# Two tiles of the output stage begun inside the first stage, and the last convolution group moved ahead of the third head pair, in a two-layer retention and convolution backbone

## The chip, the cores and the metric

The kernel runs on one core of a Trainium2 chip. The metric is the device time of one execution in microseconds (us), the median of the runs. Times in the text are us unless they are marked ns. TensorE is PE in the rows (PEld its weight loads), VectorE DVE, ScalarE ACT, GpSimd POOL, and SyncE, which only issues DMAs here, SP.

## What is computed

Two layers run over 256 context rows and 1024 latent rows of width 1024, in float32. Cut to the part that the change touches, a layer is

```python
p = modulate(x, sh1, sc1) @ w_in[l]                      # 1024 -> 3072: q, k, v, g, a, b
q, k = apply_rope(q), apply_rope(k) * DK ** -0.5         # 8 heads of 64
o = retention(q, k, v) forward + backward                # chunks of 128 rows, a state carried between chunks
ret = silu(g) * (group_norm(o) * gn_w + gn_b)            # 512 channels, per head
u = depthwise_conv31(a * sigmoid(b)) + conv_b            # 512 channels along the rows
conv = silu(layer_norm(u) * cln_w + cln_b)
x = layer_norm(ALPHA * x + g1 * (concat(ret, conv) @ w_out[l]))
x = layer_norm(ALPHA * x + g2 * (relu(modulate(x, sh2, sc2) @ w1) ** 2 @ w2))
```

The first layer does this for context and latent rows (10 tiles of 128 rows), the second for the latent rows alone (8 tiles; of the context it needs k and v).

## The kernel before

A float32 product is made of three passes over operands that are split into a high and a low part (`three_passes`, lines 598 to 600). Each weight unit (128x1024) is fetched to `raw`, its high part is copied by ScalarE (`split_high`, line 578) and its low part is subtracted by GpSimd (`split_low`, line 594).

**First stage of a layer.** `mix_in_plan(layer)` writes one list of entries, the plan, and every engine walks that one list in its order and does its own part of each entry. The list is made in turns: turn n begins with `("proj", n)`, one projection step of 24 matmuls. The order of the steps is the table `GROUPS`: an "AB" group is the convolution's two halves for 128 channels (up to 512 rows a step), a "Q" group is one pair of heads, one tile of rows a step. The last pair (`IN_HALVES`) is taken in two sweeps, first k and v (`K` steps), then q and g (`G` steps), whose matmuls are half as wide. A turn then has, one each where they are due:

- `load`: the split of a weight unit (lines 578 and 594);
- `evac`: ScalarE copies a step's result out of PSUM and GpSimd turns q and k by the rotary angles and scales v by the decays (lines 1464 to 1478); for "A" steps VectorE makes the gated product (line 1646);
- `post`: TensorE transposes the turned q and k and forms the tile's state update (lines 1018 and 1021);
- `scan`: once all tiles of a pair have their updates, VectorE runs the state over the chunks, 18 dependent small operations (line 1675);
- `scores` and `values`: per row block of a pair, TensorE's score matmul (line 1032), VectorE's mask (line 1683), TensorE's value matmuls (lines 1046 and 1047) and VectorE's sum (lines 1694 to 1702). ScalarE lays out q and the state for them (lines 1304 and 1314);
- `taps`: some of the 31 multiply-adds of the depthwise convolution on VectorE (line 1725);
- `ada`: in the first layer, a piece of a later modulation product (lines 682 and 1573).

Results leave through DRAM: gates by line 810, retention rows by line 815, convolution columns by line 838.

**Output stage.** Per tile j of 128 rows: SP loads retention rows (line 787), convolution columns (line 791) and gates (line 795) back. VectorE subtracts the heads' means (`centre`, lines 1746 to 1748) and takes the convolution's statistics, ScalarE squares (line 1340), VectorE forms the variance (`variance`), GpSimd raises it to the power -1/2 (line 1501), VectorE scales (`scale_heads`, line 1776), GpSimd applies weight, bias and gate in three operations (lines 1489 to 1494). TensorE transposes the convolution columns (line 1071) and then the finished 1024-wide tile (line 1080), ScalarE and VectorE split that into high and low parts (lines 1329, 1334 and 1759), and TensorE projects it (line 1087, 24 matmuls). The stage is a pipeline over the tiles: TensorE turns convolution columns of tile st, the mixed rows of tile st-2 and projects tile st-3. SP starts it once the last entry of the plan is done: ahead of the loop over tiles 2 and on stand these waits, so that tile 2's rows are fetched only when every retention row has been stored:

```python
for par in range(2):
    sp.wait_ge(S["g_st"][par], s0["g_st"] + 16 * (n * PAIRS // 2))
    sp.wait_ge(S["o_st"][par], s0["o_st"] + 16 * (n * PAIRS // 2))
```

Behind the output stage come the first layer norm and the MLP, which the change does not touch but for the PSUM banks that they use.

## Time and profile before

| | us |
|---|---|
| median of 3 runs | 2915.35 (2913.56 to 2917.58) |
| the profiled execution, its own time | 2916.22 |
| its span | 2914.4 |
| TensorE busy | 2728.8 (94% of the span) |
| VectorE busy | 1949.5 (67%) |
| GpSimd busy | 1081.9 (37%) |
| ScalarE busy | 718.8 (25%) |
| mean granted TensorE clock | 0.966 of full |

The first stage of the first layer ends at about 498 us of the span and its output stage starts projecting at about 536; in the second layer these are about 2024 and 2057. The rows from the trace stand in a section below. A timeline row is: start, duration from the first to the last of the merged instructions, engine, line, operation, what it writes and reads, its size and count, and in brackets how long the engine stood idle before it and on whom it waited. A window row gives for each engine the busy time in that stretch (and the number of instructions), then the granted TensorE clock (1.00 is 2.4 GHz, 0.50 is 1.2 GHz), the share of the DMA engines and GB/s.

### The profile page before, as it was taken

To read this page: it belongs to the slowest core of one execution; us is meant where nothing else is said; L and a number is where in the kernel's file an instruction comes from. 1 tells how busy PE (TensorE), PEld (TensorE's weight loads), DVE (VectorE), ACT (ScalarE), POOL (GpSimd) and SP (SyncE) were. 2 spreads that over 40 slices of the span, in tenths; PEclk is the share of its full clock that TensorE was granted. 3 is DMA by queue.
4 is the path that set the end of the run, shared out by engine and by line. 5 is a ranking of instruction groups with operands and counts; after the bars stand their busy time and mean duration, and the time that the engine had idled before them with its cause. 6 is when DMAs were issued, how large, how long until landed. Compare 5 with 4: busy or idle time off the path is not lost.

```text
span 2914.4 us, 37990 instructions
## 1 busy us (share of the span) xinstructions
PE 2728.8 (94%) x13644; PEld 2246.2 (77%) x13644; DVE 1949.5 (67%) x3295; ACT 718.8 (25%) x1490; POOL 1081.9 (37%) x1081
## 2 busy tenths in 40 slices
PE   6999999797999999999999699998788999999996
PEld 4777787576888888888887478788677888888885
DVE  4789658856776776677678789647755454454456
ACT  3233343434111101111111423344523111111111
POOL 1344454753111111111112545554763323323325
PEclk9999999898999999999999799999899999999998
DMA  8322232621222222222220212112521111111111
GB/s 246 93 89 68 88 100 69 183 76 51 66 73 72 72 72 72 72 76 75 66 44 22 100 49 62 48 58 62 154 75 45 52 43 50 50 43 50 50 43 65
DMA packets 246657, 214.68 MB, mean 74 GB/s; under 512 B 60384, under 2 KB 203280, under 8 KB 246544
## 3 DMA queue, kind: packets, MB, share of 16 engines
q1 hardware_dynamic: 149488, 120.94, 13.8%
q10 hardware_dynamic: 97056, 92.29, 10.3%
q8 instruction: 64, 1.05, 0.2%
q14 instruction: 49, 0.40, 0.0%
HBM read 190.56 MB, written 22.63 MB: 73 GB/s over the span
## 4 chain that ended last, share of the span: by engine, by line
PE 80%; DVE 11%; POOL 3%; DMA 2%; issue 1%; ACT 1%; SPq 1%; ACTq 0%; POOLq 0%; DVEq 0%
PE bank L598 14%; PE bank L600 14%; PE bank L599 14%; PE bank L1114 9%; PE bank L1115 9%; PE bank L1116 9%; DVE bank L1725 2%; PE bank L976 1%; PE bank L682 1%; PE bank L978 1%; PE bank L977 1%; DVE work L1675 1%; PE bank L1047 1%; PE bank L1021 1%; PE bank L1046 1%
## 5 line engine op out<-in xcount | busy, mean ns | idle before, releaser
L1550 POOL TENSOR_TENSOR w_lo<-raw,w_hi 128x1024 fp32r<-128x1024 f32 x120 | 288.2, 2402 | 1125.1 <-ACT w_hi L1381 1125.1
L1114 PE MATMUL bank<-x_hl,w_hi 128*128 128x512 f32 (+1 forms) x1280 | 475.2, 371 | 0.0
L1820 DVE TENSOR_TENSOR work<-work 128x512 f32<-128x512 f32 (+1 forms) x160 | 157.8, 987 | 471.6 <-ACT work L1369 470.7
L1115 PE MATMUL bank<-x_hl,w_hi 128*128 128x512 f32 (+1 forms) x1280 | 473.3, 370 | 0.0
L1116 PE MATMUL bank<-x_hl,w_lo 128*128 128x512 f32 (+1 forms) x1280 | 472.7, 369 | 0.0
L1844 DVE TENSOR_TENSOR work<-work,bank 128x512 f32<-128x512 f32 x576 | 389.7, 685 | 122.5 <-PE bank L600 111.6
L598 PE MATMUL bank<-w_hi,h_hi 128*128 128x512 f32 x1152 | 450.7, 391 | 7.4 <-DVE work L1844 5.4
L599 PE MATMUL bank<-w_lo,h_hi 128*128 128x512 f32 x1152 | 448.9, 390 | 0.0
L600 PE MATMUL bank<-w_hi,h_lo 128*128 128x512 f32 x1152 | 448.9, 390 | 0.0
L1725 DVE SCALAR_TENSOR_TENSOR bank<-work,bank 128x512 f32<-128x512 f32 (+1 forms) x580 | 406.9, 702 | 18.5
L1381 ACT ACTIVATE w_hi<-raw 128x1024 fp32r<-128x1024 f32 x120 | 126.8, 1059 | 775.2 <-PE bank L600 584.0
L1114 PEld LDWEIGHTS bank<-x_hl,w_hi 128*128 128x128 f32 x1280 | 243.1, 190 | 45.3 <-ACT work L1369 5.2
L1116 PEld LDWEIGHTS bank<-x_hl,w_lo 128*128 128x128 f32 x1280 | 242.7, 190 | 40.5
L1115 PEld LDWEIGHTS bank<-x_hl,w_hi 128*128 128x128 f32 x1280 | 242.9, 190 | 39.8
L598 PEld LDWEIGHTS bank<-w_hi,h_hi 128*128 128x128 f32 x1152 | 216.6, 188 | 59.1 <-DVE work L1844 9.1
L600 PEld LDWEIGHTS bank<-w_hi,h_lo 128*128 128x128 f32 x1152 | 216.5, 188 | 45.1
L599 PEld LDWEIGHTS bank<-w_lo,h_hi 128*128 128x128 f32 x1152 | 216.7, 188 | 44.5
L598 PE MATMUL bank<-w_hi,x_hl 128*128 128x512 f32 (+1 forms) x608 | 230.4, 379 | 0.0
L1842 DVE TENSOR_TENSOR bank<-bank,work 128x512 f32<-128x512 f32 x320 | 221.4, 692 | 0.2
L599 PE MATMUL bank<-w_lo,x_hl 128*128 128x512 f32 (+1 forms) x608 | 219.5, 361 | 0.0
L600 PE MATMUL bank<-w_hi,x_hl 128*128 128x512 f32 (+1 forms) x608 | 219.4, 361 | 0.0
L1369 ACT ACTIVATE work<-bank 128x512 f32<-128x512 f32 (+1 forms) x160 | 88.6, 554 | 528.5 <-PE bank L1116 526.8
(141 smaller groups left out, 4462.4 us busy)
## 6 DMA issues: line engine op xcount, KB each, us to landing
raw<-in_w_ff ACTq DMA_DIRECT2D x128, 512.0 KB
work<-in_w_ada SPq DMA_DIRECT2D x48, 512.0 KB
plain_words<-in_w_ada ACTq DMA_DIRECT2D x64, 256.0 KB
raw<-in_w_in SPq DMA_DIRECT2D x60, 256.0 KB
plain_words<-in_w_ada SPq DMA_DIRECT2D x16, 512.0 KB, 12.0
raw<-in_w_out SPq DMA_DIRECT2D x10, 512.0 KB
gate_rows<-work SPq DMA_DIRECT2D x72, 64.0 KB, 1.6
retention_rows<-work SPq DMA_DIRECT2D x72, 64.0 KB, 1.6
```

Source lines behind the costliest of these rows:

```text
L598: nc.tensor.matmul(out_ps, hi, whi, start=first, stop=False)
L599: nc.tensor.matmul(out_ps, hi, wlo, start=False, stop=False)
L600: return nc.tensor.matmul(out_ps, lo, whi, start=False, stop=last)
L1114: nc.tensor.matmul(o, slot(mlp_slot(l, f), 0)[:, wc], x_hi[:, k, cols], start=k == 0, stop=False)
L1115: nc.tensor.matmul(o, slot(mlp_slot(l, f), 0)[:, wc], x_lo[:, k, cols], start=False, stop=False)
L1116: mm = nc.tensor.matmul(o, slot(mlp_slot(l, f), 1)[:, wc], x_hi[:, k, cols], start=False, stop=k == KT - 1)
L1381: nc.scalar.activation(slot(mlp_slot(l, sl), 0), raw[:, un % 2, :], ACT.Copy).then_inc(w_high, 1)
L1550: nc.gpsimd.tensor_tensor(slot(mlp_slot(l, sl), 1), raw[:, un % 2, :], slot(mlp_slot(l, sl), 0).bitcast(F32), ALU.subtract).then_inc(w_rea ...
L1725: nc.vector.scalar_tensor_tensor(into, taps_in, wcol, acc_ps, ALU.mult, ALU.add).then_inc(S["conv_op"], 1)
L1820: nc.vector.tensor_tensor(a32, a32, a32, ALU.mult).then_inc(S["h_sq"], 1)
L1842: nc.vector.tensor_tensor(gated, gated, gate2[:, cond_of(t), hc], ALU.mult).then_inc(S["y_gated"], 1)
L1844: nc.vector.tensor_tensor(X[:, t, hc], X[:, t, hc], gated, ALU.add).then_inc(S["y_read"], 1)
```

## The change

It has two parts, both in the plan, and what they need elsewhere.

- `GROUPS`: the last convolution group ("AB", 3) now stands ahead of the third head pair ("Q", 2). The pair's ten steps and the convolution's taps of that group so run side by side, and the K steps of the fourth pair now follow the ten Q steps directly.
- `EARLY = 2`: tiles 0 and 1 of the output stage are taken up as entries of the plan. New entries are `cv_load`, `cvt`, `cnorm` (load, transpose and normalise the convolution columns), `o_load`, `gn_cent`, `gn_var`, `gn_scale`, `mixtr` (the retention rows up to the split of the finished tile). Their inputs are placed in rows of X that are free at that time (`early_piece`). The projection of tiles 0 and 1 and everything of tiles 2 and on stays behind the plan, and the waits for all stored retention rows ahead of tile 2 stay.
- PSUM banks are dealt out anew (`ps_scores`, `ps_values`, `ps_cvt`, `ps_z`, `ps_m`, `tr_bank`): only the last three of the late scores and values use other banks, where before the late ones did.

```diff
-GROUPS = [("AB", 0), ("AB", 1), ("Q", 0), ("AB", 2), ("Q", 1), ("Q", 2), ("AB", 3), ("Q", 3)]
+GROUPS = [("AB", 0), ("AB", 1), ("Q", 0), ("AB", 2), ("Q", 1), ("AB", 3), ("Q", 2), ("Q", 3)]
 IN_HALVES = (3,)
 UNIT_OF = {group: sum(2 if kind == "AB" else 4 for kind, _ in GROUPS[:i]) for i, group in enumerate(GROUPS)}
 PROJ_BANKS = 3
+EARLY = 2
...
+        plan += [entry for due, entry in hoisted if due <= n]
+        hoisted = [(due, entry) for due, entry in hoisted if due > n]
+        if taps_left and not taps and any(a[0] == "taps" and a[1] == 3 for a in plan):
+            taps_left = False
+            hoisted += [(n + 2, ("cv_load", 0)), (n + 2, ("cv_load", 1)), (n + 4, ("cvt", 0)), (n + 5, ("cnorm", 0)),
+                      (n + 5, ("cvt", 1)), (n + 6, ("cnorm", 1))][:4 if layer else 6]
+        if layer and ("scan", PAIRS - 1) in plan and not second:
+            second = True
+            hoisted += [(n + 1, ("cvt", 1)), (n + 2, ("cnorm", 1))]
+        for j in range(EARLY):
+            if (PAIRS - 1, tiles[j]) in valued - valued_before:
+                hoisted += [(n + i, (name, j)) for i, name in ((0, "o_load"), (2, "gn_cent"), (3, "gn_var"), (4, "gn_scale"), (6, "mixtr"))]
         n += 1
...
         def ps_scores(r, late):
 
-            return (banks[r % 2] if late else banks[5])[:, 0:2 * P]
+            return banks[(5, 0)[late % 2]][:, 0:2 * P]
 
         def ps_values(r, late):
-            return banks[2 + r % 2] if late else banks[6]
+            return banks[(6, 1)[late % 2]]
+
+        def ps_cvt(j):
+            return (banks[3] if j < EARLY else banks[j % 2])[:, :]
         ps_conv, ps_ada = banks[3], banks[7]
+        ps_z, ps_m = (banks[2], banks[4]), (banks[3], banks[7])
 
...
-                        if r in (first_rows, first_rows + 1):
-                            j = r - first_rows
-                            if j == 0:
-                                sp.wait_ge(S["conv_op"], s0["conv_op"] + 4 * TAPS * R)
-                                sp.wait_ge(S["cv_st"], s0["cv_st"] + 64)
-                            sp.wait_ge(S["o_st"][j], s0["o_st"] + 16 * (n * (PAIRS - 1) // 2 + 1))
-                            o_rows_of(j)
+                    if a[0] == "cv_load":
+                        j = a[1]
+                        sp.wait_ge(S["conv_op"], s0["conv_op"] + 4 * TAPS * R)
+                        sp.wait_ge(S["cv_st"], s0["cv_st"] + 64)
+                        cv_rows_of(j)
+                    if a[0] == "o_load":
+                        j = a[1]
+                        r = n * (PAIRS - 1) + j
+                        sp.wait_ge(S["o_st"][r % 2], s0["o_st"] + 16 * (r // 2 + 1))
+                        o_rows_of(j)
+                        sp.wait_ge(S["g_st"][r % 2], s0["g_st"] + 16 * (r // 2 + 1))
+                        sp.wait_ge(S["cvt_done"], s0["cvt_done"] + EARLY)
...
-                for j in range(2, n):
-                    sp.wait_ge(S["cvt_done"], s0["cvt_done"] + j - 1)
+                for j in range(EARLY, n):
+                    if l == 0 and j == EARLY:
+                        sp.wait_ge(S["gn_var"], s0["gn_var"] + EARLY)
+                    if l == 0 and j == EARLY + 1:
+                        sp.wait_ge(S["mix_a"], s0["mix_a"] + 1)
+                    if j >= EARLY + 2:
+                        sp.wait_ge(S["gn_cent"], s0["gn_cent"] + j - 1)
                     o_rows_of(j)
-                    cv_rows_of(j)
...
+                def turn_mix(j):
+
+                    pe.wait_ge(S["mix_a"], s0["mix_a"] + j + 1)
+                    pe.wait_ge(S["cnorm"], s0["cnorm"] + max(j + 1, EARLY))
+                    if j:
+                        pe.wait_ge(S["mix_lo"], s0["mix_lo"] + j)
+                    elif l == 0:
+                        pe.wait_ge(ada_row, ADA_OWN[-1] + 1)
+                    for k in range(KT):
+                        mm = nc.tensor.transpose(ps_m[k // 4][:, (k % 4) * P:(k % 4 + 1) * P], X[:, T[j], k * P:(k + 1) * P], ident)
+                    mm.then_inc(S["mixtr_done"], 1)
+
+                def project_mix(j):
+
+                    pe.wait_ge(S["mix_lo"], s0["mix_lo"] + j + 1)
+                    if j == 0:
+                        pe.wait_ge(S["evac_q"], s0["evac_q"] + n * PAIRS)
+                        pe.wait_ge(S["post_evac"], s0["post_evac"] + counted["turned"][-1])
+                        pe.wait_ge(S["u_evac"], s0["u_evac"] + NT * PAIRS)
+                    if j >= 2:
+                        pe.wait_ge(S["z_read"], s0["z_read"] + j - 1)
+                    project(pe, l, IN_UNITS, T[j], ps_z[j % 2][:, :], j == 0, j == n - 1, S["z_done"])
 
                 if l:
...
+                turn_conv(EARLY)
+                project_mix(0)
+                for st in range(EARLY + 1, n + 3):
...
+                    elif a[0] == "cvt":
+                        turn_conv(a[1])
+                    elif a[0] == "mixtr":
+                        turn_mix(a[1])
...
+                    elif a[0] == "gn_scale":
+                        silu_gate(a[1])
+                    elif a[0] == "mixtr":
+                        mix_high(a[1])
...
                         split_low(pool, l, a[1])
+                    elif a[0] == "cvt":
+                        conv_power(a[1])
+                    elif a[0] == "gn_var":
+                        heads_power(a[1])
+                    elif a[0] == "gn_scale":
+                        heads_affine(a[1])
...
-                    if st in (1, 2):
-                        split_low(pool, l, IN_UNITS + 3 + st)
...
+                    if st in (EARLY, EARLY + 1):
+                        split_low(pool, l, IN_UNITS + 4 - EARLY + st)
...
+                    elif a[0] == "cvt":
+                        conv_stats(a[1])
+                    elif a[0] == "cnorm":
+                        conv_shift(a[1])
+                    elif a[0] == "gn_cent":
+                        centre(a[1])
+                    elif a[0] == "gn_var":
+                        variance(a[1])
+                    elif a[0] == "gn_scale":
+                        scale_heads(a[1])
+                    elif a[0] == "mixtr":
+                        low_part(a[1])
```

In the program itself the change shows at three places of the first layer. On the change's side the lines are numbered anew: 1132 and 1133 are the value matmuls (before 1046, 1047), 1119 the scores (1032), 1105 the transposes of a `post` (1018), 1054 the transposes of a finished mixed tile (1080), 1042 those of convolution columns (1071).

TensorE, from the last projection step to the first transposes of the output stage, before:

```order
L1046 MATMUL bank<-work 128x64 x2
L1047 MATMUL bank<-work 128x256
L1032 MATMUL bank<-work 128x256
L1018 MATMUL bank<-work 128x128
L1032 MATMUL bank<-work 128x256
L1046 MATMUL bank<-work 128x64 x2
L1047 MATMUL bank<-work 128x256
L1018 MATMUL bank<-work 128x128
L1032 MATMUL bank<-work 128x256
```

and with the change, from the same place (two more sets of value matmuls follow, then the columns of tile 2, line 1042):

```order
L1119 MATMUL bank<-work 128x256
L1132 MATMUL bank<-work 128x64 x2
L1133 MATMUL bank<-work 128x256
L1105 MATMUL bank<-work 128x128
L1054 MATMUL bank<-work 128x128 x8
L1119 MATMUL bank<-work 128x256
L1132 MATMUL bank<-work 128x64 x2
L1133 MATMUL bank<-work 128x256
L1054 MATMUL bank<-work 128x128 x8
L1119 MATMUL bank<-work 128x256
```

Before, the transposes of mixed tiles stand behind all scores and values; now the two tiles' transposes stand between them. Each engine walks the same list, so ScalarE's split of mixed tile 0 likewise stands ahead of its layouts of q and state for the next row.

GpSimd in the last two turns of that stage with the change (1588 to 1592 turn q of one tile, before 1464 to 1468; 632 is the split of a weight unit, before 594; 1551 to 1556 are weight, bias and gate of a tile, before 1489 to 1494; 1543 is the power, before 1501):

```order
L1592 TENSOR_TENSOR work<-work 128x64
L1551 TENSOR_TENSOR work<-work 128x512
L1553 TENSOR_TENSOR work<-work 128x512
L1556 TENSOR_TENSOR work<-work 128x512
L1543 TENSOR_TENSOR work<-work 128x8
L632 TENSOR_TENSOR w_lo<-raw,w_hi 128x1024 x2
L1588 TENSOR_TENSOR work<-work 128x64
L1589 TENSOR_TENSOR work<-work 128x64
L1588 TENSOR_TENSOR work<-work 128x64
L1589 TENSOR_TENSOR work<-work 128x64
L1591 TENSOR_TENSOR work<-work 128x64
L1592 TENSOR_TENSOR work<-work 128x64
```

Before, lines 1551 to 1543 of these were not there: the last tile's rotation stood behind the two splits alone. Tile 1's three operations (1551 to 1556) follow next.

VectorE where the third pair ends and the fourth begins, with the change (1855 is the scan, 1905 taps, 1863 the mask of the scores, 1874 to 1882 the sums of the values):

```order
L1850 MEMSET work 128x64
L1851 MEMSET work 128x64
L1855 SCALAR_TENSOR_TENSOR work<-work 128x64 x18
L1905 SCALAR_TENSOR_TENSOR bank<-work,bank 128x256 x7
L1863 TENSOR_TENSOR work<-bank,work 128x256
L1905 SCALAR_TENSOR_TENSOR bank<-work,bank 128x256 x7
L1874 TENSOR_TENSOR work<-bank,work 128x128
L1877 SCALAR_TENSOR_TENSOR work<-bank,work 128x64 x2
L1882 TENSOR_TENSOR work<-bank,work 128x128
L1863 TENSOR_TENSOR work<-bank,work 128x256
```

Before, this scan had no taps behind it (those of channels 0 to 383 were done, those of the last 128 not yet begun), and the steps around it were the six of the last convolution group. Now seven taps stand between the scan and the first scores' mask, and seven behind it.

## Rows read from the trace of the kernel before

**Rows 1.** Chain that ended last, share of the span by engine.

```profile
PE 80%; DVE 11%; POOL 3%; DMA 2%; issue 1%; ACT 1%; SPq 1%; ACTq 0%; POOLq 0%; DVEq 0%
```

**Rows 2.** Windows: third pair of layer 0, then both boundaries of the stages.

```profile
340.00:400.00 60.00, 59.73 (x312) 47.73 (x311) 15.03 (x56) 23.15 (x70) 29.21 (x46) 1.00 0.32 95
...
500.00:536.00 36.00, 15.74 (x56) 12.23 (x57) 27.19 (x62) 14.15 (x29) 21.45 (x21) 0.54 0.66 203
...
2027.00:2058.00 31.00, 14.72 (x56) 10.51 (x57) 23.14 (x52) 13.65 (x28) 19.49 (x21) 0.58 0.66 197
```

**Rows 3.** Timeline of PE, boundary of layer 0.

```profile
497.47 0.28 PE L600 MATMUL bank<-h_hi,x_hl 128*128 128x256 f32 x1
...
513.34 1.08 PE L1071 MATMUL bank<-work 128*128 128x128 f32 x4 [1.42 <-DVE work L1702]
...
535.71 0.78 PE L598 MATMUL bank<-w_hi,x_hl 128*128 128x512 f32 x1
...
543.20 0.47 PE L598 MATMUL bank<-w_hi,x_hl 128*128 128x512 f32 x1
```

**Rows 4.** Timeline of PE, boundary of layer 1.

```profile
2023.68 0.28 PE L600 MATMUL bank<-h_hi,x_hl 128*128 128x256 f32 x1
...
2057.44 0.78 PE L598 MATMUL bank<-w_hi,x_hl 128*128 128x512 f32 x1
...
2065.93 0.48 PE L598 MATMUL bank<-w_hi,x_hl 128*128 128x512 f32 x1
```

**Rows 5.** Whom PE waited for, 440 to 500 and 1990 to 2024: total, times, longest.

```profile
PE bank L1046 <- DVE work L1683: 2.3, 4, 0.9
...
PE bank L1046 <- DVE work L1683: 2.7, 1, 2.7
```

**Rows 6.** Timeline of DVE: scans, seven taps of 256, a mask.

```profile
298.28 6.98 DVE L1675 SCALAR_TENSOR_TENSOR work<-work 128x64 f32<-128x64 f32 x18
...
310.58 0.42 DVE L1683 TENSOR_TENSOR work<-bank,work 128x256 f32<-128x256 f32 x1
...
458.00 4.08 DVE L1675 SCALAR_TENSOR_TENSOR work<-work 128x64 f32<-128x64 f32 x18
...
483.25 3.63 DVE L1725 SCALAR_TENSOR_TENSOR bank<-work,bank 128x256 f32<-128x256 f32 x7
...
1856.05 8.48 DVE L1675 SCALAR_TENSOR_TENSOR work<-work 128x64 f32<-128x64 f32 x18
```

**Rows 7.** Line 1675 from 290 to 306: its durations in ns.

```profile
L1675 DVE SCALAR_TENSOR_TENSOR work<-work x18: 268/272/2422, 298.3 to 305.0; 128x64 f32<-128x64 f32 x18
```

**Rows 8.** Timeline of PE where a pair begins, layers 0 and 1.

```profile
311.05 0.66 PE L1046 MATMUL bank<-work 128*128 128x64 f32 x4 [1.79 <-DVE work L1683]
...
1853.38 0.44 PE L1018 MATMUL bank<-work 128*128 128x128 f32 x2 [1.76 <-POOL work L1468]
...
1858.85 0.59 PE L1032 MATMUL bank<-work 128*128 128x256 f32 x2
...
1867.96 0.81 PE L1046 MATMUL bank<-work 128*128 128x64 f32 x4 [2.08 <-DVE work L1683]
```

**Rows 9.** Timeline of POOL: two splits, a rotation's end, power, weight operation.

```profile
496.83 4.67 POOL L594 TENSOR_TENSOR w_lo<-raw,w_hi 128x1024 fp32r<-128x1024 f32 x2 [1.69 <-ACT w_hi L578]
...
503.01 0.35 POOL L1468 TENSOR_TENSOR work<-work 128x64 f32<-128x64 f32 x1
...
516.50 1.65 POOL L1501 TENSOR_TENSOR work<-work 128x8 f32<-128x8 f32 x1 [0.24 <-DVE work L1768]
...
528.64 1.28 POOL L1489 TENSOR_TENSOR work<-work 128x512 f32<-128x512 f32 x1 [0.70 <-DVE work L1776]
```

**Rows 10.** Timeline of ACT: first half of the split of a mixed tile.

```profile
525.58 1.48 ACT L1329 ACTIVATE bank<-bank,work 128x128 f32<-128x128 f32 x4 [1.74 <-PE bank L1080]
```

**Rows 11.** DMA issues by line: size, median us to landing.

```profile
work<-retention_rows SPq DMA_DIRECT2D x18, 256.0 KB, 4.2
```

**Rows 12.** Timeline of SP: tile 2's retention rows.

```profile
517.94 0.32 SPq L787 DMA_DIRECT2D work<-retention_rows  x1
```

More of the change, by code:

```diff
@@ L149, in freed_early @@
         return since < n or (since == n and in_pair)
-    while n < len(steps) or posts or len(valued) < PAIRS * len(tiles) or pieces or finished or stored:
+    while n < len(steps) or posts or len(valued) < PAIRS * len(tiles) or pieces or finished or stored or hoisted:
+        valued_before = set(valued)
         if n < len(steps):
@@ new lines, in low_part @@
+                def low_part(j):
+                    dve.wait_ge(S["mix_hi"], s0["mix_hi"] + j + 1)
+                    cols = slice(T[j] * P, (T[j] + 1) * P)
+                    for half in range(2):
+                        last = nc.vector.tensor_tensor(x_lo[:, 4 * half:4 * half + 4, cols], ps_m[half][:, :].rearrange("p (a b) -> p a b", b=P),
+                                                       x_hi[:, 4 * half:4 * half + 4, cols].bitcast(F32), ALU.subtract)
+                    last.then_inc(S["mix_lo"], 1)
@@ L1778, in _ @@
-                centre(0)
-                variance(0)
-                scale_heads(0)
-                for st in range(1, n + 4):
+                for st in range(EARLY, n + 4):
                     if st >= 4:
```

302 lines of the change are left out of this document (160 added, 142 removed).

## The prediction

> **What bounds the kernel.** I read the chain of waits first: TensorE carries 80% of it, VectorE 11% [rows 1]. So a change pays where TensorE stands still or runs at the lower clock. The windows show where: at the boundary of layer 0 it is busy 15.7 of 36 us, at that of layer 1 14.7 of 31, at a mean granted clock of 0.54 and 0.58, against 59.7 of 60 at 1.00 within the third pair, where VectorE has work for only 15 of the 60 [rows 2]. The timeline gives the boundary's length. Call E the end of the last projection step of the first stage: 497.6 in layer 0, 2023.9 in layer 1. Tile 0's projection starts at E+38.1 and tile 1's at E+45.6; in layer 1 at E+33.5 and E+42.0 [rows 3, 4].
>
> **What must be weighed.** The change brings tile 0's projection forward. But TensorE's queue has tile 2's transposes ahead of tile 1's projection, and tile 2's retention rows are still fetched only after the last row is stored. So I count to tile 1's projection, and then ask how far the shift lasts. The sums below are against the profiled execution, 2916.2 (0.9 above the median of 2915.35).
>
> **The order of the groups, layer 0.**
> - The third pair now has taps beside it. A Q turn of 7 taps is what the second pair had; VectorE was idle for three quarters of this stretch [rows 2]. Cost 0, covered by TensorE's own steps.
> - Third pair to fourth: the K step that follows is half as long. The same sequence (Q step, two splits of weights on GpSimd ahead of a rotation, short step) exists in layer 1: TensorE waits 1.76 on GpSimd there, and from there to the next scores are 1858.85 - 1853.38 = 5.5 for a post and a short step, where they take 4.0 at the full clock; the clock is at its lower level (0.50) for part of it [rows 8]. 1.8 + 1.5 = **+3.3.** Bounds: 0 (in layer 0 that pair used to be followed by a long step, and no wait was seen) and 4.
> - The third pair's scan has seven taps behind it and then the first scores' mask. From the end of the post: 1.0 to the scan, 7.0 scan, 3.6 taps, 0.4 mask = 12.0 [rows 6]. TensorE has two half-length steps in that time: 4.7 (at the low clock) + 3.2 and 1.2 of small work = 9.1. Idle 3.0, and 1.3 for the lower clock after it: **+4.3.** Bounds: 0 (scan of 4.1, as at 458) and 6 (scan of 8.5, as at 1856) [rows 6].
> - Waits that go: the second pair's 1.79 shrinks to 1.0, with six taps behind its scan where seven were [rows 8]; the four waits on masks behind taps in the G steps, 2.3, go with the taps [rows 5]. **-3.1.**
> - Moved in front of E: transposes of two tiles' columns, 0.65 each, **+1.3**; moved behind E: one row of scores and values, **-1.5** (the fourth pair's rows start a turn later).
>
> E of layer 0 moves by +4.3.
>
> **The scan's price** rests on a behaviour that the trace shows: of the 18 dependent operations the usual one takes 272 ns, the longest 2422 ns [rows 7], about the length of one split on GpSimd (4.67 for two) [rows 9]. Two splits beside the scan make 4.1 into 7.0. The Trainium skill, "SBUF — State Buffer", section "SBUF: two separate sides", says that a VectorE operation with two SBUF inputs and a GpSimd operation take turns on one shared port pair, each for its whole instruction; the 2422 ns operation agrees. Had the two engines not shared it, the idle of 3.0 would be 0.1 and layer 0 some 4 better. The new scan again has the fourth pair's last two weight splits beside it, so I take 7.0.
>
> **The tail, layer 0.** GpSimd sets it. Its prices: rotation 1.9 (501.5 to 503.36), power 1.65, weight, bias and gate 3 x 1.3 = 4.0, split 2.35 [rows 9]. The order there is now rotation, tile 0's three operations, tile 1's power, two splits, the last rotation, tile 1's three. Tile 0's three need the scaled heads, at E-1.0; then E+3.0, 4.7, 9.3, and the last rotation is done at E+11.3 (before: E+5.8). TensorE's post waits for it, then: transposes of tile 0 (2.0 at the low clock) to 13.6; ScalarE's split of it, 1.48 + 1.1 [rows 10], to 16.3; only then ScalarE lays out q for row 8, so scores 17.0 and values 18.8; transposes of tile 1 to 20.8, its split to 23.5; scores of row 9 at 24.2, the last values by 27.0, the last sum at E+28.3 (before: about E+15.5, ahead of 513.34 [rows 3]). Tile 0 is projected at **E+28.1**, ten earlier.
> Tile 2: store seen to land 2.0 later, 30.3; load 4.2 [rows 11], 34.5; means, column statistics and variance on VectorE 3.7, 38.2; power 39.9; a split that stands ahead, 42.3; three operations 46.3; transposes, **tile 1's projection at E+48.9** (before E+45.6): +3.3. Tile 3 costs GpSimd 2.2 + 2.35 + 4.0 = 8.6 against TensorE's turn of 7.5 to 8.5 between two projections [rows 3, 4], and tile 4 6.2, so the shift falls to 1.8 and then **+1.2**, where TensorE is the bound again. Bounds -3 (store and load as fast as an idle queue allows: 1.6 and 2.5) and +4 (the store's landing as slow as before, when 4.8 passed to the issue of tile 2's load [rows 12]). I stand near the middle, since the six loads that crowded that queue are now earlier.
>
> Layer 0: 4.3 + 1.2 = **+5.5**.
>
> **Layer 1.** The wait of 1.76 stands at one pair's start instead of another's. Of the two waits behind scans, 2.08 and 2.7 [rows 5, 8], each with 1.4 for the clock, the first becomes 0.9 + 0.5 (long steps cover it), the second goes with the taps, and the third pair's scan, of 8.5 without taps, gives 1.8 + 1.4. Sum -3.0, and +1.3 for the columns: E moves by -1.7. Tail: rotation done at E+7.2 (splits ahead of tile 0's operations here), tile 0's operations 11.2, transposes 13.3, split 16.0, last values 17.9, last sum E+19.1. Tile 0 is projected at E+21.0. Tile 2's rows at 25.5, its operations 37.3, tile 1's projection at **E+39.2** (before E+42.0): -2.8; nothing in the next tiles takes that back (-2.9). Layer 1: **-4.6**. Bounds -10 and 0.
>
> **Sum**: +5.5 - 4.6 = +0.9, 2917.1 against this execution and 2916 against the median. Most of the 10 to 12.5 us by which tile 0 comes earlier are lost in the wait for tile 2.
>
> **Rivals.**
> 1. *The gain holds.* If tile 1's projection is not kept by tile 2's chain, layer 0 gives 4.3 - 10 and layer 1 -1.7 - 12.5, together -20: 2895. For it: the rows' windows have that much idle. Against: the two waits on stored rows stand, and TensorE's order puts the transposes of tile 2 first. 0.08.
> 2. *Layer 0's new waits don't come.* If rotation and splits are ready when the short K steps end, 7.6 less: 2908; with the chain of tile 2 also 2 to 3 shorter in each layer, 2903. For: on the old boundary of layer 0 nothing waited. Against: the steps were twice as long. 0.25.
> 3. *Slower.* VectorE becomes the bound in the K steps of layer 0. A turn of seven taps, mask and sum is 3.6 + 0.4 + 1.1 = 5.1, TensorE's turn 4.1 to 4.9. It decides if the scan takes 8.5: then 1.5 more at the first mask, 0.7 in each of three turns, and a lower clock twice, 3.0: 6.6 in all; 2923. With the slow bound of the tail 2926. 0.22.
> 4. *Nearly nothing*, my forecast, with the two layers of opposite sign: 0.45.
>
> That the change does not do what it says is excluded by the order of the program: both tiles' transposes stand ahead of the last scores.
>
> **Numbers.** A measurement of this kernel can tell about 0.2%, 5.8 us, from no change; so "same" is 2909.5 to 2921.2. Rivals 1 and most of 2 are faster, most of 3 slower, and of 4 a tenth on each side: faster 0.33, same 0.42, slower 0.25. The range 2902 to 2927 leaves out rival 1 and the ends of 2 and 3. The likeliest case alone has 2910 to 2922.
>
> **What would show it.** In the profile after: tile 0's projection 8 to 13 us earlier, counted from E, in both layers, followed by a new stop of TensorE of about 10 until tile 2's transposes; a wait on GpSimd and one on the mask at the start of the fourth pair of layer 0; the last rotation of layer 0 behind tile 0's three operations; no waits on masks in the G steps. If the stop behind tile 0's projection is under 4, rival 1 is right and I am wrong; if the waits at the fourth pair are missing, rival 2.

## The result, and the profile after

| | before | after |
|---|---|---|
| median, 5 runs each | 2914.81 (2912.92 to 2917.58) | 2931.36 (2930.89 to 2932.87) |
| the profiled execution, its span | 2914.4 | 2929.0 |
| its own time | 2916.22 | 2930.89 |

The changed kernel is slower: the ratio is 1.0057, with a 95% interval of 1.0046 to 1.0068. The prediction was 2916, with 2902 to 2927 as its range; the result lies above that range.

The chain that ended last, by engine, after the change. The shares are those of [rows 1] within two points:

```profile
PE 80%; DVE 9%; POOL 4%; DMA 2%; issue 2%; ACT 1%; SPq 1%; POOLq 0%; ACTq 0%; DVEq 0%
```

The windows that answer to [rows 2]: the same 60 us in layer 0, then from the end of the last projection step (E) to one or two us ahead of tile 0's projection, in both layers:

```profile
340.00:400.00 60.00, 60.00 (x307) 47.89 (x306) 56.77 (x96) 19.52 (x69) 29.65 (x58) 1.00 0.20 61
508.50:536.00 27.50, 14.48 (x57) 11.49 (x57) 10.50 (x25) 12.36 (x36) 13.67 (x14) 0.65 0.22 67
2035.00:2058.00 23.00, 12.09 (x41) 9.21 (x42) 8.02 (x22) 12.48 (x30) 16.39 (x16) 0.66 0.27 81
```

VectorE's taps now fill the third pair (56.8 of 60 busy, before 15.0) and TensorE does not wait there. At the boundaries TensorE stands still for about half of the time, as before.

The timeline of TensorE, layer 0, with the rows that answer to [rows 3]: the stage's first transposes of a post, the last step's last matmul, the projections of tiles 0 and 1, and the first transposes behind the output stage:

```profile
129.60 0.38 PE L1105 MATMUL bank<-work 128*128 128x128 f32 x2
...
508.23 0.28 PE L638 MATMUL bank<-h_hi,x_hl 128*128 128x256 f32 x1
...
536.96 0.59 PE L636 MATMUL bank<-w_hi,x_hl 128*128 128x512 f32 x1
...
557.67 0.78 PE L636 MATMUL bank<-w_hi,x_hl 128*128 128x512 f32 x1
...
656.05 0.38 PE L994 MATMUL bank<-work 128*128 128x128 f32 x2
```

and layer 1, which answers to [rows 4]: last matmul of E, tiles 0 and 1, end of the output stage:

```profile
2034.46 0.28 PE L638 MATMUL bank<-h_hi,x_hl 128*128 128x256 f32 x1
...
2059.94 0.48 PE L636 MATMUL bank<-w_hi,x_hl 128*128 128x512 f32 x1
...
2079.34 0.78 PE L636 MATMUL bank<-w_hi,x_hl 128*128 128x512 f32 x1
...
2173.60 0.27 PE L994 MATMUL bank<-work 128*128 128x128 f32 x1
```

From such rows I take four lengths for every kernel below: each layer's first stage (from its first transposes of a post to E) and its output stage (from E to the first transposes behind it). One execution differs from the next by up to about 1.5 in one of them. What lies ahead of layer 0's first post is in none of the four: it took 129.6 in the profiles of before and after and up to 133.0 in the others, so the four lengths need not add up to the difference of two medians. Each ratio is to runs of the kernel before made beside it, which is why I give gains as differences of ratios, against both measurements of the changed kernel (1.0057 and 1.0049).

| us | stage 1, layer 0 | output, layer 0 | stage 1, layer 1 | output, layer 1 | median | ratio to before (95%) |
|---|---|---|---|---|---|---|
| before | 368.2 | 143.5 | 302.7 | 134.3 | 2914.81 | |
| after | 378.9 | 147.5 | 300.5 | 138.9 | 2931.36 | 1.0057 (1.0046 to 1.0068) |
| after_again | 378.3 | 146.5 | 300.0 | 138.9 | 2930.08 | 1.0049 (1.0034 to 1.0065) |
| groups_only | 371.3 | 144.7 | 299.5 | 136.1 | 2917.72 | 1.0006 (0.9996 to 1.0016) |
| retention_late | 374.2 | 152.4 | 302.1 | 145.2 | 2938.25 | 1.0078 (1.0063 to 1.0093) |
| square_later | 374.5 | 147.5 | 298.6 | 134.1 | 2925.11 | 1.0027 (1.0015 to 1.0038) |
| mixtr_late | 379.1 | 139.7 | 301.7 | 136.7 | 2926.63 | 1.0035 (1.0023 to 1.0046) |
| splits_behind | 378.5 | 142.6 | 299.7 | 135.7 | 2926.76 | 1.0040 (1.0025 to 1.0054) |
| load23 | 378.2 | 143.3 | 302.1 | 136.3 | 2926.71 | 1.0039 (1.0025 to 1.0053) |
| proj1_first | 376.8 | 150.2 | 303.0 | 138.8 | 2935.71 | 1.0065 (1.0048 to 1.0082) |
| taps_held | 373.5 | 147.4 | 301.4 | 138.5 | 2928.93 | 1.0047 (1.0031 to 1.0063) |
| scan_free | 373.9 | 147.5 | 297.6 | 138.7 | 2924.38 | 1.0031 (1.0020 to 1.0042) |
| mix_load23 | 379.2 | 138.9 | 302.0 | 134.6 | 2922.49 | 1.0022 (1.0013 to 1.0032) |
| full5 | 372.6 | 135.2 | 301.3 | 134.2 | 2911.24 | 0.9990 (0.9980 to 0.9999) |
| full6 | 374.6 | 136.4 | 302.2 | 131.1 | 2909.72 | 0.9981 (0.9972 to 0.9990) |
| full7 | 370.9 | 135.4 | 299.7 | 130.8 | 2903.55 | 0.9963 (0.9949 to 0.9977) |
| full8 | 369.4 | 134.7 | 297.9 | 130.8 | 2898.83 | 0.9940 (0.9926 to 0.9953) |
| plain_best | 365.6 | 145.5 | 294.9 | 135.2 | 2905.02 | 0.9963 (0.9950 to 0.9977) |
| before_splits | 368.2 | 141.9 | 303.2 | 135.0 | 2916.89 | 1.0006 (0.9996 to 1.0015) |

The first two rows say where the time went: layer 0 lost 10.7 in the first stage and 4.1 in the output stage; layer 1 gained 2.2 and lost 4.6. These sum to +17.2, the spans differ by 14.6. Most of the other -2.6 lies ahead of layer 1's first post, and at least 1.5 of it is not the change's: in the profile of before one projection step there took 7.3 where 5.8 is usual.

**Where TensorE waits now.** Its timeline at the fourth pair, at the early transposes of columns and in the G steps of layer 0:

```profile
404.25 0.44 PE L1105 MATMUL bank<-work 128*128 128x128 f32 x2 [1.76 <-POOL work L1592]
...
417.28 1.11 PE L1132 MATMUL bank<-work 128*128 128x64 f32 x4 [4.86 <-DVE work L1863]
...
458.77 0.63 PE L1042 MATMUL bank<-work 128*128 128x128 f32 x4 [1.73 <-ACT work L1310]
...
496.18 0.63 PE L1132 MATMUL bank<-work 128*128 128x64 f32 x4 [0.89 <-issue]
...
502.39 0.63 PE L1132 MATMUL bank<-work 128*128 128x64 f32 x4 [1.69 <-issue]
```

The first two I had forecast, the last three not. (Two more waits that I had not forecast, 0.85 and 0.46 on ScalarE ahead of the transposes of a post, stand between the third and the fourth.) The profile names no engine for the last two, but ScalarE's timeline has the answer. These are its rows around them, and around the start of the late rows of layer 1, where TensorE waits 3.57:

```profile
494.93 0.63 ACT L1298 ACTIVATE work<-work 128x512 f32<-128x512 f32 x1 [2.20 <-DVE work L1765]
495.47 0.61 ACT L1426 ACTIVATE work<-work 64x128 f32<-64x128 f32 x2
...
501.14 0.63 ACT L1298 ACTIVATE work<-work 128x512 f32<-128x512 f32 x1 [3.00 <-DVE work L1765]
501.68 0.61 ACT L1426 ACTIVATE work<-work 64x128 f32<-64x128 f32 x2
...
2035.18 0.63 ACT L1298 ACTIVATE work<-work 128x512 f32<-128x512 f32 x1 [3.00 <-DVE work L1765]
2035.71 1.99 ACT L616 ACTIVATE w_hi<-raw 128x1024 fp32r<-128x1024 f32 x2
2037.61 0.61 ACT L1426 ACTIVATE work<-work 64x128 f32<-64x128 f32 x2
```

The square of an early tile (line 1298) stands on VectorE's means (line 1765), and the state's layout for the next row (line 1426) stands behind the square. Each time the value matmul starts 0.1 after that layout ends (496.18, 502.39 and 2038.32).

### The profile page after: what moved, and what is told of

It reads as the page before. It is cut to its first block, busy times and chain, and to the rows that moved or that the text cites. A ratio compares the mean times of both kernels' runs of the same rounds, so it can differ in the third digit from the quotient of the medians.

```text
span 2929.0 us, 37993 instructions
## 1 busy us (share of the span) xinstructions
PE 2727.4 (93%) x13644; PEld 2248.9 (77%) x13644; DVE 1953.5 (67%) x3295; ACT 718.5 (25%) x1490; POOL 1082.1 (37%) x1081
## 4 chain that ended last, share of the span: by engine, by line
PE 80%; DVE 9%; POOL 4%; DMA 2%; issue 2%; ACT 1%; SPq 1%; POOLq 0%; ACTq 0%; DVEq 0%
PE bank L636 15%; PE bank L638 14%; PE bank L637 14%; PE bank L1182 9%; PE bank L1183 9%; PE bank L1184 9%; DVE work L1855 1%; PE bank L720 1%; PE bank L1133 1%; PE bank L1132 1%; PE bank L1108 1%; PE bank L1022 1%; PE bank L1119 1%; PE bank L1023 1%; PE bank L1024 1%
## 5 line engine op out<-in xcount | busy, mean ns | idle before, releaser
L1660 POOL TENSOR_TENSOR w_lo<-raw,w_hi 128x1024 fp32r<-128x1024 f32 x120 | 288.3, 2403 | 1122.3 <-ACT w_hi L1473 1122.3
L1184 PEld LDWEIGHTS bank<-x_hl,w_lo 128*128 128x128 f32 x1280 | 243.1, 190 | 40.3
L632 POOL TENSOR_TENSOR w_lo<-raw,w_hi 128x1024 fp32r<-128x1024 f32 x52 | 125.5, 2418 | 259.3 <-ACT w_hi L616 259.3
```

The source lines that it names most:

```text
L1184: mm = nc.tensor.matmul(o, slot(mlp_slot(l, f), 1)[:, wc], x_hi[:, k, cols], start=False, stop=k == KT - 1)
L1660: nc.gpsimd.tensor_tensor(slot(mlp_slot(l, sl), 1), raw[:, un % 2, :], slot(mlp_slot(l, sl), 0).bitcast(F32), ALU.subtract).then_inc(w_rea ...
```

## The experiments

### The order of the groups by itself

groups_only is the kernel before with the one line of the table changed.

```diff
-GROUPS = [..., ("Q", 1), ("Q", 2), ("AB", 3), ("Q", 3)]
+GROUPS = [..., ("Q", 1), ("AB", 3), ("Q", 2), ("Q", 3)]
```

> The kernel before with the new order of the groups alone. Theory (the early tiles cost the time, the order of groups little): the waits at the fourth pair of layer 0 (1.76 on GpSimd, 4.9 on the mask) are there as in the changed kernel, those behind columns and retention rows (1.73, 0.85, 0.46, 0.89, 1.69) are not; E of layer 0 moves by +4 to +5, E of layer 1 by -5, and the output stages stay as long as before: 2912 to 2915. Rival (the order of groups costs the time): E of layer 0 moves by +10 as in the changed kernel, 2922 or more.

It ran at 1.0006: no difference. TensorE's two waits at the fourth pair, by its timeline:

```profile
405.68 0.44 PE L1018 MATMUL bank<-work 128*128 128x128 f32 x2 [1.77 <-POOL work L1468]
...
418.80 0.66 PE L1046 MATMUL bank<-work 128*128 128x64 f32 x4 [3.44 <-DVE work L1683]
```

Both come with the order, as forecast, and the stage grows by 3.1 in layer 0 and shrinks by 3.2 in layer 1; the output stages are 1.2 and 1.8 longer, which is near the spread. Two parts of the expectation failed: the small waits of 0.85 and 0.46 on ScalarE are here too, so they belong to the order and not to the early tiles, and E of layer 1 moved by less than 5. With 1.0006 for the order alone, nearly all of the loss belongs to the early tiles. The changed kernel again, for the spread:

> The changed kernel once more, for the spread of its steps from one profiled execution to the next: E of layer 0 within 1.5 of its first value when counted from the first post, the wait on the first mask of the fourth pair between 3 and 5, time 2930 to 2934. Rival (the 4.9 there was a chance of one execution that made the result): 2926 or less.

It came to 1.0049, an interval that overlaps the first one; its wait at the first mask was 3.48, so the 4.86 above is one execution's. Where an edit below gains 3 to 5, its interval overlaps that of this second measurement; there the lengths and rows carry the argument more than the time does.

### Columns or retention rows

In the kernel retention_late only the columns of tiles 0 and 1 are early (the gates of tiles 2 and 3 are then loaded behind those of tiles 0 and 1):

```diff
-                hoisted += [(n + i, (name, j)) for i, name in ((0, "o_load"), ...
+                hoisted += [(len(steps) + 5 + i + j, (name, j)) for i, name in ((0, "o_load"), ...
```

> The changed kernel with only the columns of tiles 0 and 1 early: their retention rows are loaded, centred, scaled and turned behind the last values. Theory (of the 7.6 by which the early tiles put off E of layer 0 beyond the new order of groups, some 3 are the columns' and the rest the retention rows'): E of layer 0 as with the later squares, about 3 behind the run with the order of groups alone; the output stage then has all of tile 0's chain in front of it, tile 1's projection at E+46 to E+52. Rival (the columns alone put E off by 6 or more, by their transposes and by the wait for ScalarE ahead of tile 1's): E as in the changed kernel.

The first stage of layer 0 is 2.9 longer than with the order alone: TensorE's wait of 1.73 is still there, and the two tiles' transposes are the rest. It is 4.7 shorter than in the changed kernel. But the output stages are 5 to 6 longer: the early retention rows do pay there, and the sum is 2938. The price ahead of E in layer 0 is thus 3 for the columns and 4 to 5 for the retention rows.

### What stands behind an early entry

square_later changes one word on ScalarE, so that the square has its means ready when its turn comes:

```diff
-                    elif a[0] == "gn_cent":
+                    elif a[0] == "gn_var":
                         square(a[1])
```

> The changed kernel with ScalarE's squares of tiles 0 and 1 one entry later in its list (at the variance, not at the means). Theory (ScalarE stands on the means with the layouts of the next row behind it): TensorE's waits of 0.9 and 1.7 on values ahead of E go in layer 0, one of 0.9 and part of one of 3.6 in layer 1: -4 to -5 against the changed kernel, 2926 to 2928. Rival (those waits end on masks or on GpSimd): nothing, 2930 to 2932.

1.0027. Both waits on values ahead of E of layer 0 (0.89 and 1.69) are gone and that stage is 4.4 shorter; in layer 1 the first stage is 1.9 and the output stage 4.7 shorter. The theory holds. The gain, 6 to 9, was more than the 4 to 5 that I had expected, since the late rows of layer 1 have the same wait at their start.

mixtr_late puts the mixed tiles' transposes and splits behind the last values:

```diff
-... (4, "gn_scale"), (6, "mixtr"))]
+... (4, "gn_scale"), (len(steps) + 4 - n + j, "mixtr"))]
```

> The changed kernel with the transposes and splits of mixed tiles 0 and 1 moved behind the last values in the plan. Theory (queue order: ahead of the last rows they put off the last store, and with it tile 2's load, by which tile 1's projection is kept): last sum of layer 0 from E+29 to about E+17.5, tile 1's projection from E+49.3 to about E+40; in layer 1 6 earlier; together -14 to -18 against the changed kernel: 2913 to 2917. Rival (something else keeps tile 2: GpSimd's order or the queue of loads): the last sum comes earlier, but tile 1's projection moves by less than 3 in each layer: 2926 or more.

1.0035, a gain of 4 to 6 where I had 14 to 18. The last sum of layer 0 came at E+19.1 (E+29.1 in the changed kernel), close to the E+17.5 expected, but what it gave was smaller. In layer 0 tile 1 is projected at E+41.7 (E+49.2 in the changed kernel), in layer 1 at E+42.9 (44.6). Layer 1 gained little, and VectorE's timeline shows a new wait in the old one's place:

```profile
2058.29 1.29 DVE L1780 TENSOR_TENSOR x_hl<-bank,x_hl 128x512 fp32r<-128x512 f32 x2 [4.75 <-ACT x_hl L1325]
2059.50 0.68 DVE L1763 TENSOR_REDUCE work<-work 128x8 f32<-128x512 f32 x1
```

Tile 2's means (line 1763) stand behind the low part of tile 1 (line 1780), which waits for ScalarE.

splits_behind moves the last two weight splits behind the last step's evacuation:

```diff
-            early = len([... if freed_early(u, since, n)])
+            early = len([... if freed_early(u, since, n) and n < len(steps) - 1])
```

> The changed kernel with the last two weight splits of the first stage behind the last step's evacuation on ScalarE and GpSimd instead of ahead of it. Theory (GpSimd's list holds the last rotation back by the two splits, 5.1): TensorE's wait of 4.0 ahead of the last post of layer 0 and of 2.8 in layer 1 go, the last sums come 4 to 5 and 3 to 4 earlier, and so does everything behind: -6 to -8, 2924 to 2926. Rival (the splits only move ahead of tile 1's three operations, and something else keeps the rows): 0 to -2, 2930.

1.0040, a gain of 3 to 5 where I had 6 to 8, though the output stages did as expected: 4.9 shorter in layer 0, 3.2 in layer 1. In the kernel before the same edit is worth nothing:

> The kernel before with the last two splits of the first stage behind the last evacuation. Theory (there too they hold the last rotation): TensorE's wait of 3.1 in layer 0 and 1.1 in layer 1 ahead of late scores shrink to 1 and 0.5, and the output stage starts as much earlier: -2 to -3, 2912 to 2913. Rival (GpSimd's tiles set the output stage, and the splits then stand ahead of tile 0's operations): no difference.

1.0006, as the rival said: no difference. That GpSimd's operations on the tiles keep the output stage there was the rival's reason; no run shows it.

### What keeps tile 1's projection

In the changed kernel TensorE stands still for most of the time between the projections of tiles 0 and 1. GpSimd's timeline shows the stop, and SP's the load that ends it:

```profile
521.23 1.26 POOL L1556 TENSOR_TENSOR work<-work 128x512 f32<-128x512 f32 x1
544.78 0.56 POOL L1538 TENSOR_TENSOR work<-work 128x1 f32<-128x1 f32 x1 [22.29 <-DVE work L1773]
...
552.04 1.27 POOL L1551 TENSOR_TENSOR work<-work 128x512 f32<-128x512 f32 x1 [2.51 <-DVE work L1800]
```

```profile
539.37 0.32 SPq L825 DMA_DIRECT2D work<-retention_rows  x1
```

Tile 2's rows are asked for 1.8 behind the last sum, and GpSimd has nothing to do for 22.3. proj1_first puts tile 1's projection ahead of tile 2's transposes:

```diff
                         turn_mix(st - 2)
-                    if st >= 4:
+                    if st == 3:
+                        project_mix(1)
+                    if st >= 5:
                         project_mix(st - 3)
```

> The changed kernel with tile 1's projection ahead of tile 2's transposes on TensorE. Theory (from tile 1 on VectorE's sum with the residual, its scaling of the heads, GpSimd's three operations and the next transposes make one ring that runs at its own pace, so a shift at its start is kept to the end): tile 1 is projected some 14 earlier, tile 2 by 3.6 in layer 0 and 4.4 in layer 1, and all later tiles by as much: 2922 to 2925. Rival (GpSimd's work sets tiles 3 and on by itself): tile 2 comes earlier, tile 4 does not: 2929 to 2932.

1.0065: the theory is refuted where it said that tile 2 would come earlier. Tile 1 was projected at 544.3, 6.7 behind tile 0, yet tile 2 at E+59.7, later than in the changed kernel (E+57.6). The timeline of TensorE there (tile 2's transposes, tile 5's columns, tile 3's transposes, tile 2's projection):

```profile
556.77 1.97 PE L1054 MATMUL bank<-work 128*128 128x128 f32 x8 [2.49 <-POOL work L1558]
563.68 1.11 PE L1042 MATMUL bank<-work 128*128 128x128 f32 x4 [4.95 <-DMA work<-conv_columns]
565.92 1.97 PE L1054 MATMUL bank<-work 128*128 128x128 f32 x8 [1.12 <-POOL work L1558]
567.54 0.78 PE L636 MATMUL bank<-w_hi,x_hl 128*128 128x512 f32 x1
```

Tile 2's projection stands behind tile 3's transposes. The longest wait in these rows, 4.95, is on tile 5's columns, but the last to end is that on GpSimd. Moving work of TensorE into the stop gained nothing, so I tried to start the chain through VectorE and GpSimd earlier. load23 starts it earlier, with the retention rows of tiles 2 and 3 asked for when the row two behind theirs is stored:

```diff
+                    for j in range(EARLY, EARLY + 2):
+                        if a[0] == "values" and a[1:3] == (PAIRS - 1, T[j + 2]):
+                            r = n * (PAIRS - 1) + j
+                            sp.wait_ge(S["o_st"][r % 2], s0["o_st"] + 16 * (r // 2 + 1))
...
+                            o_rows_of(j)
```

> The changed kernel with the retention rows of tiles 2 and 3 fetched two rows behind their own store instead of behind the last one. Theory (the wait for all stores and the queue of loads behind it keep tile 2's and 3's means, and with them GpSimd, idle for 22 in layer 0): tile 2's means start right behind the last sum (4.4 earlier), GpSimd's wait of 2.5 on tile 2's scaling goes, tile 1 is projected at E+42 to E+44 instead of E+49.3, and 4 to 6 earlier in layer 1: -9 to -13 against the changed kernel, 2919 to 2923. Rival (tile 2 is kept by its columns or by GpSimd's own order): less than 3, 2929 or more.

1.0039, a gain of 3 to 5 where I had 9 to 13; tile 1 came at E+46.1 and E+42.0. GpSimd's last operation on tile 2 and TensorE's rows there:

```profile
549.36 1.27 POOL L1563 TENSOR_TENSOR work<-work 128x512 f32<-128x512 f32 x1
```

```profile
553.52 1.11 PE L1049 MATMUL bank<-work 128*128 128x128 f32 x4 [8.78 <-DMA work<-conv_columns]
554.43 1.91 PE L1061 MATMUL bank<-work 128*128 128x128 f32 x8
```

Tile 2 is ready at 550.6, but its transposes (line 1061) stand behind those of tile 4's columns (line 1049), which are fetched late. Again a new wait in the old one's place.

### Together

mix_load23 is mixtr_late with load23 and with tile 2's means ahead of tile 1's low part; full5 adds square_later and splits_behind.

> Mixed tiles' transposes behind the last values, retention rows of tiles 2 and 3 fetched early, and tile 2's means ahead of tile 1's low part on VectorE (in the run with the transposes alone that low part, at E+28, had taken the place of the loads as what tile 2's means waited for). Theory: tile 1 is projected at E+34 to E+37 in both layers (E+41.7 and E+42.9 with the transposes alone): -10 to -14 beyond that run's -6, 2912 to 2916. Rival (GpSimd needs its 9 a tile anyway and had begun on tile 2 as early as it could): within 4 of the run with the transposes alone, 2922 or more.

> All of it: squares one entry later, mixed tiles' transposes behind the last values, the last two splits behind the last evacuation, retention rows of tiles 2 and 3 early, tile 2's means ahead of tile 1's low part. Theory (queue order and loads cost the change its gain; with them mended two early tiles pay): E of layer 0 at +6 against the kernel before, tile 1's projection at E+32 to E+35: 2896 to 2906, faster than before by 0.3% or more. Rival (the gains overlap, since GpSimd's turn of 9 for tiles 2 and 3 keeps tile 1's projection): 2908 or more.

1.0022 and 0.9990. Both gained less than expected, and both times fall where the rivals had them (2922 or more, 2908 or more): tile 1's projection stood at E+40.2 and E+41.4 in the first, where I had 34 to 37, and at E+37.5 and E+40.3 in the second. full5 is as fast as the kernel before, just below it. GpSimd's wait for tile 2 was still long there:

```profile
530.68 0.56 POOL L1545 TENSOR_TENSOR work<-work 128x1 f32<-128x1 f32 x1 [10.92 <-DVE work L1780]
```

full6 takes tile 2's and tile 3's columns, tile 2's means, statistics and square ahead of mixed tile 0, and tile 2's scaling ahead of tile 1's low part.

> As full5, but tile 2's whole preparation (its columns' and tile 3's transposes on TensorE, means and statistics on VectorE, the square on ScalarE) ahead of mixed tile 0, and tile 2's scaling ahead of tile 1's low part. Theory (GpSimd stands idle for 10.9 between tile 1's last operation and tile 2's power, since tile 2's statistics wait behind tile 1's low part; what GpSimd starts earlier comes back whole at tile 1's projection): the idle shrinks to 4 or less, tile 1's projection from E+37.5 to about E+32 in layer 0, from E+40.3 to E+34 in layer 1: -10 to -13 against full5, 2898 to 2902. Rival (the splits of mixed tiles 0 and 1, now later, keep it): less than 4, 2907 or more.

0.9981. GpSimd's idle time was cut into three pieces, and their sum, 13.0, is no smaller than the 10.9 before:

```profile
526.27 0.56 POOL L1549 TENSOR_TENSOR work<-work 128x1 f32<-128x1 f32 x1 [5.19 <-DVE work L1784]
531.42 1.64 POOL L1554 TENSOR_TENSOR work<-work 128x8 f32<-128x8 f32 x1 [4.60 <-DVE work L1800]
536.29 2.40 POOL L632 TENSOR_TENSOR h_lo<-raw,h_hi 128x1024 fp32r<-128x1024 f32 x1 [3.22 <-ACT h_hi L616]
```

The rival's figure came true in layer 0 (tile 1 at E+38.0, in full5 E+37.5); in layer 1 tile 1 came 2.9 earlier (E+37.4) and the output stage gained 3.1.

### The scan

taps_held has no taps in the turn of the third pair's scan; scan_free takes the two weight splits beside it three turns later.

```diff
+        if ("scan", 2) in plan[-3:]:
+            room = 0
         while taps and room > 0:
```

```diff
-            most = 2 if n in group_end else 1
+            most = 0 if ("Q", PAIRS - 2, NT - 1) in steps[n - 3:n] else 2 if n in group_end or ("Q", PAIRS - 2, NT - 1) in steps[n - 5:n - 3] else 1
```

> The changed kernel with no taps in the turn of the third pair's scan, nothing else. Theory (the taps behind the scan are the larger part of that wait): wait from 3.3 to 4.9 to below 0.5 in layer 0, layer 1 as it was (no taps stand there): -3 to -5 against the changed kernel, 2927 to 2929. Rival (the scan alone, 6.7, covers the two half steps): -1, 2930 or more.

> The changed kernel with the two weight splits that stand beside the third pair's scan taken three turns later on ScalarE and GpSimd. Theory (GpSimd's splits beside the scan make it long): the scan falls from 6.7 to 4.1 to 4.6 in layer 0 and from about 8 in layer 1, TensorE's wait for the first mask of the fourth pair falls by 2 to 2.7 in each layer, one wait on a rotation (1.76) goes: -4 to -7 against the changed kernel, 2925 to 2928. Rival (the scan is long for another reason, the taps ahead of it or the DMAs): it stays at 6 or more, 0 to -2.

1.0047 and 1.0031; the first stage of layer 0 is 5.4 and 5.0 shorter than in the changed kernel, and scan_free shortens layer 1's by 2.9. The wait on the mask fell to 0.41 and 0.27: without the taps, or with the short scan, the two half-length steps cover nearly all of it. The wait on the rotation stayed at 1.76, against my expectation for scan_free. In the time taps_held gained at most 3. The scan's 18 operations in ns (lowest, median, highest), changed kernel and scan_free:

```profile
L1855 DVE SCALAR_TENSOR_TENSOR work<-work x18: 274/276/2423, 406.6 to 413.1; 128x64 f32<-128x64 f32 x18
```

```profile
L1855 DVE SCALAR_TENSOR_TENSOR work<-work x18: 280/284/290, 409.7 to 413.0; 128x64 f32<-128x64 f32 x18
```

full7 is full6 with taps_held, full8 is full7 with scan_free; plain_best has the order of the groups, taps_held, scan_free and splits_behind, and no early tiles.

> full6 with no taps in the turn of the third pair's scan. Theory (in layer 0 seven taps of 3.6 stand between that scan and the first mask): TensorE's wait of 3.3 to 4.9 there shrinks below 0.5: -3 to -4 against full6. Rival (the wait is the scan's own, made long by the two weight splits beside it): -1 or less.

> full7 with the two splits taken away from the third pair's scan. Theory: the wait that is left behind the scan (2.1 in layer 0, 2.6 in layer 1) and the rotation's 1.8 shrink: -2 to -5 against full7, 2899 to 2902. Rival (what is left there is the clock and small posts): no difference.

> full8 without early tiles: the kernel before with the new order of the groups, no taps in the turn of the third pair's scan, the splits away from that scan and behind the last evacuation. Theory (two early tiles pay once their entries stand behind the rows): E of layer 0 near its place before, the output stages as in the run with the order of groups alone, 2907 to 2912, so that of full8's -16 some 8 to 12 are the early tiles'. Rival (the repairs around the scan alone make full8's gain): 2902 or less.

0.9963, 0.9940 and 0.9963. full8 is the fastest: 2898.8, faster than before by 0.6% (0.47 to 0.74). plain_best came to 2905, between theory (2907 or more) and rival (2902 or less). So of full8's 0.6% the larger part, 0.37%, comes without any early tile, from the repairs around the scan, the order of the groups and the two splits moved behind, of which the order alone and those splits alone were each worth nothing (1.0006). The rest, 0.23% or some 6 to 7 us (the difference of the two ratios, whose intervals just overlap), comes with the early tiles together with all that full6 does for tiles 2 and 3; no run has the early tiles of full8 without those.

## Why the prediction was wrong

- **The order of the groups, layer 0: right.** Its terms were +3.3, +4.3, -3.1 and -1.5, together +3.0; groups_only showed +3.1. The wait on GpSimd was 1.77, as said. The one on the mask was 3.4 to 4.9 instead of 3.0; at 4.86 TensorE had run the steps ahead of it at a granted clock of 1.00, at 3.44 the clock was 0.50 for part of them. That the sum came so close is partly luck, since the 0.85 and 0.46 on ScalarE stood in no term and one execution differs from the next by about 1.5. Layer 1: -3.0 said, -3.2 measured.
- **"Moved in front of E": the step that failed first.** I priced there only what TensorE itself has to do, +1.3. The columns cost 2.9, that 1.3 and the wait of 1.73, since tile 1's transposes stand behind ScalarE's normalising of tile 0. The retention rows' entries on ScalarE and VectorE I had put at nothing, without asking what is queued behind them: 4.1 to 4.7 in layer 0 (both profiles of the changed kernel less retention_late), and square_later gives 3.8 to 4.4 back. E moved by +10.7, not by +4.3.
- **The tail of layer 0, counted from E: right.** Tile 0 was said at E+28.1 and came at E+28.4, the last sum E+28.3 and E+29.1, tile 1's projection E+48.9 and E+49.2. Two of its terms missed and cancelled: VectorE started on tile 2's rows 2.7 after they were asked for instead of 4.2, and GpSimd then waited 2.5 for tile 2's scaling, which stood in no term. That TensorE would stand still behind tile 0 because of tile 2's rows was right too.
- **"The shift falls to 1.2": wrong.** It stayed: +3.7 at tile 1, +4.1 at the end of the stage. I had let tiles 3 and 4 take up part of it. In all 19 profiles, from the start of tile 2's projection to the end of the output stage, layer 0 took 88.9 to 90.5 and layer 1 84.4 to 85.8, whether tile 2 came at E+45.6 (full8) or at E+62.5 (retention_late): what tile 2 loses or gains is kept. Why is argued and not shown. From 565 to 640 in the changed kernel VectorE waits for a projection seven times (10.2 in all), GpSimd for VectorE's scaling six times (9.4) and TensorE for GpSimd four times (2.5), which looks like a ring through the three. But TensorE stands still for so little there that its own work may set the pace as well, and no run took the two apart.
- **Layer 1: E right, the tail wrong.** The first stage was 2.2 shorter (said: 1.7). But tile 0 came at E+25.2 instead of E+21.0 and tile 1 at E+44.6 instead of E+39.2. ScalarE again: the square of tile 1, which stands 3.0 on its means, and two weight splits (1.99 together) are ahead of the next row's layouts, and TensorE waits 3.57. square_later takes 4.7 out of that output stage. Layer 1 was said to gain 4.6; its stages lost 2.4.
- **The rivals.** The gain that holds: its test, a stop under 4 behind tile 0's projection, failed. The waits that do not come: both came. The slower one had its mechanism in VectorE's K steps with a scan of 8.5; in layer 0 the scan took 6.7, and at the masks of the fourth pair no wait stood beyond the first. So the result came out on its side, but by another mechanism, which none of my cases held.

In sum: 6.4 in E of layer 0, 2.9 in a shift that did not fade, and in layer 1 0.5 less in the first stage and 7.5 more in the output stage (+4.6 where -2.9 stood): 16.3, of which the -2.6 outside the four stages hide some.

## What to carry to other kernels

When work is hoisted into another engine list that runs in order, price each of its instructions twice: its own time, and the time for which it stands on its input while urgent work waits behind it. A one-entry delay of an instruction that waits (the square) was worth 0.2 to 0.3% here. And before bringing one stage's start forward, find the chain that sets its later members: here it was tile 2's rows through VectorE and GpSimd, and edits that freed one of its links (load23, mixtr_late, full6) showed the next.

## What the runs showed of the hardware

An operation of VectorE can be held up for about a whole instruction of GpSimd. With two weight splits on GpSimd beside it (4.75 for the two) the scan took 6.74 in layer 0, with an operation of 2423 ns, and 8.48 in layer 1; with the splits elsewhere and nothing else changed it took 3.62 and 4.07, with no operation over 290 ns in layer 0. The Trainium skill, "SBUF — State Buffer", section "SBUF: two separate sides", says that a VectorE operation with two SBUF inputs and a GpSimd operation that reads SBUF take turns on one shared port pair, each for its whole instruction; the two runs agree for the VectorE side.

A long stop of TensorE cost more than its length. Windows of the changed kernel, layer 0: the time between the projections of tiles 0 and 1, and tile 1's projection (columns as in [rows 2]):

```profile
543.00:557.60 14.60, 2.91 (x15) 2.27 (x14) 11.36 (x23) 4.96 (x7) 9.91 (x8) 0.65 0.78 221
557.67:565.00 7.33, 7.33 (x28) 5.92 (x27) 5.74 (x7) 4.27 (x9) 6.55 (x5) 0.77 0.49 167
```

and of the kernel before, where tile 1's projection followed tile 0's almost at once:

```profile
543.20:548.90 5.70, 5.70 (x27) 4.40 (x25) 5.53 (x13) 4.27 (x9) 2.80 (x3) 1.00 0.81 232
```

The same 24 matmuls took 7.3 at a mean granted clock of 0.77 and 5.7 at 1.00. Tile 0's projection, on the other hand, was at the higher clock for more of its time than before (5.8 at 0.97 instead of 6.4 at 0.89), so the two together cost 1.1 more.
